# Products of the unit matrix in TensorE's waits, in a hybrid conv and sparse-attention layer on eight cores

## The diff under test

A helper multiplies the unit matrix by the unit matrix, repeated over the width of a destination in PSUM that is free at that time; nobody reads the result. It is called at five places: three products of width 512 at the start; one for each step of the sum of squares but the last; one for each of the first three scaled tiles and one after the first high part of h; one of 512 and one of 256 ahead of the scores; three of 512 ahead of the second conv group; and one of 256 at the head of the loop for heads 2, 3 and 4. Each call stands behind waits of its own, so that the destination is free or the time is late enough.

```diff
+            def keep_warm(dst, n=1):
+
+                width = dst.shape[-1]
+                for _ in range(n):
+                    T.matmul(dst.rearrange("p (a n) -> p a n", n=P), ident[:],
+                             ident[:].unsqueeze(1).to_broadcast([P, width // P, P]), start=True, stop=True)
+
+            keep_warm(ps_l[:, 0, 0:HALF], 3)
+
             pe.wait_ge(silu_done, 1)
...
+            for kt in range(1, KT - 1):
+                pe.wait_ge(x_summed, kt)
+                keep_warm(ps_l[:, 0, 0:HALF])
             pe.wait_ge(x_summed, KT - 1)
...
             last.then_inc(r_spread, 1)
+            for kt in range(3):
+                pe.wait_ge(x_scaled, kt + 1)
+                keep_warm(ps_l[:, 0, 0:HALF])
+            pe.wait_ge(h_high, 1)
+            keep_warm(ps_l[:, 0, 0:HALF])
...
             turn_heads(in_halves(qi_raw[:]), 1, qi_turned)
+            pe.wait_ge(ki_low, 2)
+            keep_warm(ps_l[:, 0, 0:HALF])
+            pe.wait_ge(qi_high, 2)
+            keep_warm(ps_l[:, 0, 0:2 * P])
...
                 elif t == 1:
+                    pe.wait_ge(z_done, 2)
+                    pe.wait_ge(v_low, NT - 1)
+                    keep_warm(ps_m[:, 0, :], 3)
                     pe.wait_ge(v_low, NT)
...
             for h in range(HEADS):
+                if 2 <= h < 5:
+                    pe.wait_ge(gate_copied, 1)
+                    keep_warm(ps_p[:, 0, 0:2 * P])
                 turn_p(h)
```

## The computation

```python
mod = silu(c) @ w_ada + b_ada
shift, scale, gate = split(mod, 3)
h = rmsnorm(x) * (1 + scale) + shift
cb, cc, cx, cz, q, k, v, az, qi, ki, wi = split(h @ w_in)
conv_out = cb * (conv_b + sum(conv_w[j] * shifted(cc * cx, j) for j in range(3)))
ki = layernorm(ki)
score = sum over 8 heads of wi * relu(qi . ki), causal
sel = top 256 keys of score
p = softmax(q . k * scale - slope * distance over sel)
attn_out = p @ v
y = group_rmsnorm(concat(conv_out, attn_out)) * g * silu(concat(cz, az))
out = rmsnorm(x + gate * (y @ w_out)) * final_gain
```

## Where the time went without the edit

| | before |
|---|---|
| three runs, us | 271.12, 267.12, 270.96 (median 270.96) |
| profiled execution, its own time, us | 267.45 |
| its span, slowest core (core 5), us | 265.7 |
| spans of the eight cores, us | 261.0 to 265.7 |
| mean granted TensorE clock of the cores | 0.903 to 0.956 |
| busy us: PE, DVE, ACT, POOL | 218.8, 202.2, 140.5, 157.1 |
| share of the chain that ended last: PE, DVE, DMA, ACT | 44%, 27%, 12%, 8% |

### Its profile

The page is one execution under the profiler, slowest core; times in us unless marked ns, Lnnn a source line. Parts: engine busy times, 40 slices in busy tenths (PEclk is TensorE's granted clock), DMA queues, the critical chain, the costliest instruction groups (busy, mean ns, idle before and its releaser), DMA issues.

```text
span 265.7 us, 3067 instructions; the slowest of 8 cores (261.0 to 265.7 us)
## 1 busy us (share of the span) xinstructions
PE 218.8 (82%) x1089; PEld 184.2 (69%) x1089; DVE 202.2 (76%) x332; ACT 140.5 (53%) x182; POOL 157.1 (59%) x139
## 2 busy tenths in 40 slices
PE   0145559999978999999989999998499895889890
PEld 0235448888846688888868888887498695678670
DVE  0396699981635789996999999706999799997635
ACT  1464486775786554502933434166232893979212
POOL 6420847737389207821881999199999589613330
PEclk9995759999956999999999999999599998899797
DMA  6999999939100055006607270596347640002602
GB/s 128 261 343 335 327 349 340 327 134 303 52 0 0 0 191 206 0 0 164 233 0 247 86 300 2 198 292 205 96 148 192 253 199 0 1 4 79 223 14 80
DMA packets 11075, 41.94 MB, mean 158 GB/s; under 512 B 1458, under 2 KB 1458, under 8 KB 10036
## 3 DMA queue, kind: packets, MB, share of 16 engines
q1 hardware_dynamic: 10772, 41.72, 47.9%
q10 hardware_dynamic: 288, 0.03, 0.1%
HBM read 41.22 MB, written 0.52 MB: 157 GB/s over the span
## 4 chain that ended last, share of the span: by engine, by line
PE 44%; DVE 27%; DMA 12%; ACT 8%; issue 3%; SPq 3%; POOL 1%; DVEq 0%; ACTq 0%
DMA ada<-w_ada 7%; PE ps_l L1148 6%; DMA ring_raw<-stream 5%; PE ps_l L1038 3%; PE ps_l L1039 3%; PE ps_l L1040 3%; PE ps_p L1038 2%; PE ps_p L1040 2%; PE ps_p L1039 2%; SPq L348 2%; PE ps_m L1148 2%; DVE pt L925 2%; DVE over L865 2%; PE ps_l L1049 2%; DVE logit L919 2%
## 5 line engine op out<-in xcount | busy, mean ns | idle before, releaser
L432 POOL TENSOR_TENSOR ring_lo<-ring_raw,ring_hi 128x1024 fp32r<-128x1024 f32 x39 | 97.1, 2513 | 57.7 <-ACT ring_hi L530 52.8
L530 ACT ACTIVATE ring_hi<-ring_raw 128x1024 fp32r<-128x1024 f32 x39 | 40.8, 1057 | 35.4 <-DMA ring_raw<-stream 35.3
L865 DVE TENSOR_SCALAR_CACHE_REDUCE over<-score,cand 128x1024 bf16<-128x1024 f32 x32 | 40.9, 1278 | 0.9
L1148 PE MATMUL ps_l<-wv_hi,h_both 128*128 128x512 f32 x96 | 30.2, 389 | 0.0
L759 DVE CUSTOM_DVE_ANT_0 ada<-ada,ps_m,vec 128x1024 f32<-128x1024 f32 x16 | 19.8, 1273 | 3.6 <-DMA ada<-w_ada 3.6
L1148 PEld LDWEIGHTS ps_l<-wv_hi,h_both 128*128 128x128 f32 x96 | 18.0, 188 | 3.7
L1148 PE MATMUL ps_l<-wv_lo,h_both 128*128 128x512 f32 x48 | 18.7, 389 | 0.0
L443 POOL TENSOR_TENSOR x_in<-x_in,r_all 128x1024 f32<-128x1024 f32 x5 | 12.0, 2408 | 7.0 <-DVE h_both L767 7.0
L1256 PEld LDWEIGHTS ps_m<-v_s,pt 128*128 128x128 f32 x128 | 15.4, 192 | 0.6
L1256 PE MATMUL ps_m<-v_s,pt 128*128 128x128 f32 x128 | 15.4, 273 | 0.0
L1017 PE MATMUL ps_m<-ident,silu_c 128*128 128x128 f32 x16 | 3.8, 429 | 12.0 <-DVE silu_c L748 12.0
(11 more groups left out here) (226 smaller groups left out, 633.0 us busy)
## 6 DMA issues: line engine op xcount, KB each, us to landing
ring_raw<-stream SPq DMA_DIRECT2D x47, 512.0 KB, 5.7
ada<-w_ada SPq DMA_DIRECT2D x8, 1024.0 KB, 25.6
x_in<-xt SPq DMA_DIRECT2D x8, 512.0 KB, 11.3
wv_raw<-w_v SPq DMA_DIRECT2D x4, 512.0 KB, 8.1
k_raw<-w_k SPq DMA_DIRECT2D x1, 512.0 KB, 14.8
late_b<-xo SPq DMA_DIRECT2D x1, 512.0 KB, 6.6
late_b<-final_gain SPq DMA_DIRECT2D x1, 512.0 KB, 7.2
out<-late_a SPq DMA_DIRECT2D x2, 256.0 KB, 2.4
```

Of the source, the lines that this page charges most:

```text
L432: G.tensor_tensor(part(ring_lo, name), part(ring_raw, name), part(ring_hi, name).bitcast(F32), ALU.subtract).then_inc(w_low, 1)
L530: A.activation(part(ring_hi, name), part(ring_raw, name), ACT.Copy).then_inc(w_high, 1)
L865: link(V.tensor_scalar(over[:], score[:], cand[:, 0:1].bitcast(F32), 0.0, ALU.is_ge, ALU.add, accum_out=cnt[:, 0:1]))
L1148: ins = T.matmul(dst, h[:, kt, tok], w[:, kt, :], start=(i == 0), stop=(i == 3 * KT - 1))
```

## A guess before measuring

TensorE was taken to bound most of the kernel, but mostly to wait where the change acts. 0.5 + 1.0 + 0.7 - 0.6 = 1.6 us off 270.96 gave 269.2 us, range 265.2 to 271.8 us.

## On the chip

New time over old: 1.0077, so slower.

The changed kernel takes 270.76 us (median of 22 runs, 268.42 to 273.34); the kernel before, in 22 runs of its own beside it, takes 269.00 us. The ratio is 1.0077 with a 95% interval of 1.0047 to 1.0108: slower by 0.8%, or about 2.1 us, where 0.6% faster was forecast (269.2 us against 270.96).

A forecast was written before the change was run, and what follows sets the result against it.

The forecast's parts named there:

- 0.6 us lost in the heads: Head 2's turns, held by the new wait on the gate's copy, come about 1 us later; 0.6 us lost net.
- Conv group: Ahead of the second conv group: products fit TensorE's 4.34 us idling and save it 2 us; 0.7 us counted won.
- Scores: Ahead of the scores: products delay them about 1.1 us at half clock, but the clock returns earlier; 1.0 us won.
- First stage: At h: TensorE's half clock costs about 1.9 us, but only 0.7 us can come out; 0.5 us counted won.
- the other side: Clock falls anyway; products delay h tiles, scores by 1 us each, heads lose 1: about 273.5 us; over 2% slower: 0.04.

## Looking back

### Why the prediction was wrong

**The main cause of the measured outcome is one wait.** The change makes TensorE wait, before it turns head 2's weights, until VectorE has copied the gate out of PSUM, because the unit product of heads 2 to 4 writes into that bank. With the wait added alone to the kernel before, and no unit product anywhere, the ratio is 1.0149 (1.0086 to 1.0212). With the wait kept in the changed kernel and its products taken out it is 1.0073, with both taken out 1.0024, and the changed kernel has 1.0077. From head 1's first low part to head 4's it takes 15.47 us before, 18.10 us after, 18.11 us with the wait but without the heads' products, and 15.48 us without either. The wait costs 2.6 us up to head 4. On the mean span of the cores (over all executions, of the cores whose mean granted clock was above 0.88) the changed kernel with the wait but without the heads' products is 2.1 us (1.8 to 2.5) above the kernel before, and without either it is level with it (-0.5 to 0.5). The products behind the wait make head 2 another 0.6 us late, which is gone by head 4; with products at heads 3 and 4 and no wait at head 2 the mean span is 0.9 us (0.5 to 1.4) above the kernel before, so they may have a smaller price of their own.

**The step that failed: 0.6 us lost in the heads.** The prediction saw this wait, put head 2 about 1 us later, and counted 0.6 us. It read 0.52 us of "issue" behind the copy in the chain of waits as VectorE's wait for head 2's turns, so that the wait would hide much of itself. VectorE wasn't waiting. Its timeline in the kernel before (core 5: start, us, operation) has no idle time there:

```profile
214.81 1.22 DVE L973 TENSOR_SCALAR late_b<-ps_p 128x1024 f32<-128x1024 f32 x1
215.94 1.28 DVE L925 TENSOR_TENSOR pt<-ps_l,pt 128x512 fp32r<-128x512 f32 x2
217.14 1.22 DVE L919 CUSTOM_DVE_ANT_0 logit<-ps_l,score 128x1024 f32<-128x1024 f32 x1
```

TensorE's timeline of the same core shows why. It turned head 2's weights while VectorE still masked and copied:

```profile
212.29 1.90 PE L1256 MATMUL ps_m<-v_s,pt 128*128 128x128 f32 x16
214.09 1.09 PE L1099 MATMUL ps_l<-ident,logit 128*128 128x128 f32 x8
214.95 0.49 PE L1202 MATMUL ps_l<-k_s,q 128*128 128x512 f32 x1
```

In the changed kernel (core 2) turn, high part and low part can only come one after the other behind the copy:

```profile
214.97 1.22 DVE L973 TENSOR_SCALAR late_b<-ps_p 128x1024 f32<-128x1024 f32 x1
218.04 1.29 DVE L925 TENSOR_TENSOR pt<-ps_l,pt 128x512 fp32r<-128x512 f32 x2 [1.86 <-ACT pt L680]
219.60 1.22 DVE L919 CUSTOM_DVE_ANT_0 logit<-ps_l,score 128x1024 f32<-128x1024 f32 x1 [0.27 <-PE ps_l L1224]
```

Head 2 is thus 2.3 us later on the mean of the cores (5.78 us behind head 1 instead of 3.48). A second part was left out of the sum altogether: head 3 falls back by another 1.8 us (7.94 instead of 6.15). TensorE's program has the next logits and head 1's weighted values behind those turns, and VectorE's mask and sums for the first pair of heads wait for them, by 0.27 and 0.58 us on core 2. On other cores the work ahead of the sums is itself slower: an operation of two elements (L932) takes 2.35 to 2.39 us on cores 1, 5 and 7, where it took 0.16 to 0.29 us before; the last section shows what holds such operations. How the 1.8 us divide between the two was not tried. Of both, 1.5 us come back at head 4, where 4.38 us pass instead of 5.84: VectorE's square of the conv branch (L902), later now, takes 0.69 us on every core instead of 2.14 or 2.15. The clock falls there as well, which makes the part behind it longer: on core 2 it is 0.71 in 216 to 220 us, where the kernel before had 1.00 on core 5. Between 210 and 221 us a fall begins on 23 of the 28 cores read in the four kernels of this study that have the wait, and on 1 of 32 in the four that don't. A wait that was meant to feed a product for the clock brought the clock's fall with it. The fall isn't needed for the loss, though: with the wait alone in the kernel before, core 5 kept the upper level and still idled 1.88 us.

**Conv group: 0.7 us won was counted, about 0.7 us of the stage was lost.** TensorE waits 4.34 us there, and its products ran at half clock until 193.5 us in the kernel before. The three unit products do keep the clock up (1.00 in 184 to 188 us), and the turns take 1.10 us instead of 1.97. But the first logits hang on VectorE's selection, which ends at 198.4 us in the kernel before. There TensorE was done with the second and third conv groups at about 199.8 us, just when q was ready, and its first logits had no wait (core 5):

```profile
199.84 0.47 PE L1202 MATMUL ps_l<-k_s,q 128*128 128x512 f32 x1
```

Now it is done 2 us early on seven of the eight cores and idles, and on six of these its clock falls near 200 us, in the last conv group and ahead of the second logits. First logits after the change (core 2), with the idle time before them:

```profile
199.01 0.47 PE L1223 MATMUL ps_l<-k_s,q 128*128 128x512 f32 x1 [2.02 <-issue]
...
202.86 0.73 PE L1223 MATMUL ps_l<-k_s,q 128*128 128x512 f32 x1
```

The way from the end of the selection to head 0 takes 11.1 us on the six cores whose clock falls there and 10.1 us on the two where it doesn't; before, no core's fell, and the mean was 10.15 us. Over the profiles of this study a fall between 195 and 202 us occurs on 16 of 32 cores with the conv group's products and on none of the 28 cores read without them. With the products TensorE idles about 2 us ahead of the first logits on 28 of the 32, so the idling is there in each fall but doesn't always bring it. That is shown; its worth in the time of the slowest core is not. Without these products, but with the rest of the change, the kernel took 1.0109 (1.0060 to 1.0159), and without them and the heads' part 0.9963 (0.9911 to 1.0015) where the same with them took 1.0024 (0.9993 to 1.0056). One pair points each way, and the intervals overlap. The mean span of the second pair (0.9 us below the kernel before without the conv group's products, level with it with them) speaks for a loss through them; for the first pair it is not on record.

The Trainium skill, "TensorE: Matmul & The Clock Gate", section "HAM oscillation — how this bites in real kernels", describes a kernel in which each wait for data throttles the array again, so that the next tile starts cold. The trace agrees with that in part: on core 2 the clock fell beside the 2.02 us of idling ahead of the first logits and beside the 1.89 us ahead of head 2, two places where the kernel before kept it up, but core 7 idled 2.03 us ahead of the first logits and kept the full level.

**Scores: 1.0 us counted, 1.1 us won.** This step held. The clock had fallen at 74 us before the filling began, as forecast, and the first score product came 0.27 us later on the mean; but the clock came back at about 78 instead of 84 us and the last score was summed 1.11 us sooner. Counted from the last tile of h, which itself comes 0.7 us apart in two kernels that are alike up to there, the last score is summed after 34.9 us before, 34.7 us in the kernel before with head 2's wait alone (four cores), and 33.5 to 33.8 us in all six kernels with these products.

**First stage: 0.5 us counted, 0.1 us won.** The last tile of h leaves VectorE at the same time as before, and it bounds the gain at 0.7 us, as said. But four unit products ran mostly at half clock and took 5.51 us, so TensorE began on h at 37.42 us on the profiled core, instead of 36.15 us on that of the kernel before:

```profile
36.15 0.77 PE L1049 MATMUL ps_l<-h_both,wki_cat 128*128 128x512 f32 x1 [6.25 <-DVE h_both L767]
```

It caught up only just: the products that follow start at 62.77 us on the mean, where it was 62.79. In the six profiles with these products they start 2.5 to 3.3 us behind the last tile of h, where it was 3.2, so the gain is 0.7 us at most and not the same in each.

**Sum.** Counted were 0.5 + 1.0 + 0.7 - 0.6 = 1.6 us won. The profiles' means have about 0.1 + 1.0 won up to the scores, 0.4 given back up to the end of the selection, 0.7 lost from there to head 0 and 2.6 lost in the heads, which makes 2.6 of the 2.84 us by which the mean span grew; the rest is spread over the last heads. The price named for the other side, 1 us in the heads, was the same mis-sized term. The forecast also started from 270.96 us, the median of three runs; over 22 runs the kernel before takes 269.00 us, so the starting point alone was 2 us off, as much as the effect in question. That the measured 270.76 us lies within the forecast range (265.2 to 271.8 us) is owed to that start: the same sum and range from 269.00 us would have been 267.4 us and 263.2 to 269.8 us.

### What to carry to other kernels

Filling that must first wait is not filling: on an engine that works in the order of its program, a wait for a free bank delays all work behind it, here by 2.6 us up to head 4, for a product of half a microsecond. Give such products a bank that is free already (not tried here), and before you add a wait ask when the next work in the program ran until now, not when its result is consumed. Where another engine sets the time of a stage, a higher clock can merely move TensorE's idle time, and the clock can fall at the next wait instead, as near 200 us here on 16 of 32 cores.

### What the runs showed of the hardware that was not expected

VectorE's sum of squares over 64 elements (L940) takes 0.22 us on some cores and 2.4 us on others, in the same kernel. Where it is long, it ends about when GpSimd's subtraction of 1024 elements does. On core 5 of the kernel before both of the first pair are held in this way, at 219.06 and 221.48 us, one behind the other:

```profile
219.06 2.49 DVE L940 CUSTOM_DVE_ANT_0 late_a<-late_a 128x64 f32<-128x64 f32 x1
221.48 2.37 DVE L940 CUSTOM_DVE_ANT_0 late_a<-late_a 128x64 f32<-128x64 f32 x1
...
219.06 7.02 POOL L432 TENSOR_TENSOR ring_lo<-ring_raw,ring_hi 128x1024 fp32r<-128x1024 f32 x3
```

On six of the eight cores only the second is held, and head 3 comes 5.6 us behind head 2 instead of 7.8 us. With the products at heads 3 and 4 and no wait at head 2 both are held on seven of eight cores, which makes up the 1.4 us by which its head 3 was late; in the three kernels without any part in the heads it is 4 of 24 cores. On the seven cores VectorE's operation and GpSimd's start within 0.01 us of each other. Whether the product ahead of head 3 decides which goes first was not tried. The Trainium skill, "SBUF — State Buffer", section "Who interferes with whom", says that the only contention between engines there is a port pair that VectorE and GpSimd take exclusively, the second to come waiting for the whole instruction of the first. These rows agree, with 2.4 us for an operation of 0.22 us.
